# Low weight parts of the second MLP matrix: a VectorE subtraction or an adding transfer

## The chip, the cores and the metric

One core of a Trainium2 chip runs the whole kernel as one program. The metric is the device time of one execution in microseconds (us). The kernel before took 2026.47 us as the median of three runs (2026.41, 2026.47 and 3343.63 us).

## The reference, cut to what matters

Two layers of a decoder trunk are applied to 512 prompt tokens and to 8 samples of 8 tokens, 576 tokens in all. Each layer mixes a retention branch and a recurrent branch and ends with an MLP:

```
for each of DEPTH = 2 layers:
    ...                                       # norm, projections, two branches, merge, x = x + gate1 * ...
    h2 = modulated rmsnorm(x)                 # [576, 1024]
    x  = x + gate2 * (relu(h2 @ w_mlp1)^2 @ w_mlp2)    # w_mlp1 [1024, 4096], w_mlp2 [4096, 1024]
y = final rmsnorm(x)
```

All of it is float32, and the products must keep float32 accuracy.

## The kernel before, in words

**Split products.** A weight tile (128 input rows by 1024 numbers, 512 KB) arrives from HBM as `raw`. ScalarE (ACT) copies it to `weight_h` in a rounded 32-bit format; VectorE (DVE) computes `weight_l = raw - weight_h`. The activations are split in the same way. TensorE (PE) then adds three products: high by high, low by high and high by low. A tile of the second MLP matrix (and of most others) is 8 steps of k by 2 halves of the tokens by 3 products, which is 48 matmuls (`stream_tile`, line 1732).

**Slots.** There are four slots of `raw`, which SP fills by DMA in the order of the weight stream, four tiles ahead. The streamed tiles use slots 0 and 1 of `weight_h` and `weight_l` in turn: tile m uses slot m % 2, so ACT may write for tile m only when PE is done with tile m-2 (`split_second` waits for `tile_done`).

**The MLP** is walked in four quarters of 1024 hidden features (`qt` 0 to 3). Quarter 0 streams 8 tiles of the first matrix and 8 of the second. In quarters 1 to 3 the first matrix goes through a scheme of 28 smaller products (`fast_products`, `fast_high`, `fast_low`, line 2058), which use all four weight slots in units of two half tiles; then come the 8 tiles of the second matrix, m = 0 to 7. For these 48 tiles (8 tiles, 3 quarters, 2 layers) `split_second` (line 790) makes the high part and `low_second` (line 1406) the low part. Tiles 0 and 1 are split while the last products of the fast scheme run (`split_second(qt, 0)` waits for product 22 of 28, the next one for product 24). Tile m+2 is split after tile m: ACT waits for `tile_done`, DVE first adds tile m to the residual `x` (`gated_add`, lines 1384 to 1389) and then makes the low part of tile m+2. In quarter 3 of layer 0 the same two functions also split the first two tiles of layer 1's stream, as m = 8 and 9.

**Who waits for the low part.** DVE increments `l_split`. PE waits for it at the head of each tile. SP waits for it too: once tile t is split its `raw` slot is free, and SP loads tile t+4 there.

**GpSimd (POOL)** works strictly in the order written. In an MLP it squares activations in quarter 0, adds the bias of a conditioning vector (`add_bias`, in layer 0's quarters 1 and 3, at the head of the quarter), and in quarter 3 it runs `sum_squares`: for m = 0 to 6 it waits for `x` tile m and adds its squares to `qk`, 13 operations of 128x576 (lines 1620 to 1624). `squares_ready` then lets PE compute the mean square: `mean_square` (line 1759) at the head of the next layer, and `last_mean` (line 2133) at the end of the program. `last_mean(0)` stands in PE's order between the two halves of the last tile's second half. POOL issues no DMA in the kernel before.

Of the kernel before, what the change touches and what calls it, by code (L numbers as in the profile page):

```python
# [48 lines left out]
ADA_MLP = 12  # L49
# [14 lines left out]
RAW_TILES = AT_MLP + QUARTERS * 16  # L64
LAYER_TILES = AT_MLP + 16 + (QUARTERS - 1) * 8
STREAM = DEPTH * RAW_TILES + 4
FAST_ROUNDS = QUARTERS - 1
PRODUCTS = 28
UNITS = PRODUCTS // 2
# [77 lines left out]
def build(nc, stream, ada_in, x_in, c_in, small_in, fg_in, h0_in, conv_in, wrg_in, state_in, const_in,  # L147
          y_out, ret_p_out, lru_out, conv_out, ret_s_out):
    ctx = ExitStack()
    with ctx:  # L150
# [110 lines left out]
        def sem(name):  # L261
            return ctx.enter_context(nc.semaphore(name))
# [37 lines left out]
        bias_chain = sem("bias_chain")  # L300
        half_done, x_last, last_chain = sem("half_done"), sem("x_last"), sem("last_chain")
        y_done, y_rest, stored, waited = sem("y_done"), sem("y_rest"), sem("stored"), sem("waited")
        kd_rounded, kd_split, v_s_rounded, v_s_split = sem("kd_rounded"), sem("kd_split"), sem("v_s_rounded"), sem("v_s_split")
        product_done, unit_high, unit_low, sums_ready = sem("product_done"), sem("unit_high"), sem("unit_low"), sem("sums_ready")
        q1_copied, q7_copied, u2_copied = sem("q1_copied"), sem("q7_copied"), sem("u2_copied")
        c11_read, c12_read, x_read, z_done, z_cut = sem("c11_read"), sem("c12_read"), sem("x_read"), sem("z_done"), sem("z_cut")
# [91 lines left out]
        @block.sync  # L398
        def _(sp):
            def load(t, slot):  # L400
                sp.dma_start(raw[:, slot, :], stream[bass.ds(t, 1)].rearrange("o p n -> (o p) n")).then_inc(raw_loaded[slot], 16)

            def load_range(lay, first, count):

                with sp.Fori(0, count // 4) as i:
                    for j in range(4):
                        sp.wait_ge(l_split, lay * LAYER_TILES + i * 4 + (first + j + 1))
                        load(lay * RAW_TILES + i * 4 + (first + j + 4), j)

            def load_ada(n, before):  # L410

                for j in range(4):
                    sp.wait_ge(ada_used, before * 4 + j + 1)
                    sp.dma_start(ada_raw[j][:], ada_in[n * 4 + j]).then_inc(ada_loaded[j], 16)

            def load_into(n, slots, loaded):

                for j in range(4):
                    sp.dma_start(slots[j][:], ada_in[n * 4 + j]).then_inc(loaded[j], 16)

            def load_step(lay, t):
                sp.wait_ge(l_split, lay * LAYER_TILES + (t + 1))
                if t >= AT_V:
                    sp.wait_ge(tile_done, lay * LAYER_TILES + (t + 1))
                load(lay * RAW_TILES + (t + 4), t % 4)

            for n in range(ADA_PROLOGUE):
                load_into(n, first_raw[n], first_loaded[n])
            for t in (2, 3):
                load(t, t)  # L430
            sp.dma_start(tables[:], const_in[:, NFIRST:NCONST]).then_inc(tables_loaded, 16)
            for dst, src in [(fg[:], fg_in), (lru_c[:], h0_in), (conv_c[:], conv_in)]:
                sp.dma_start(dst, src).then_inc(params_loaded, 16)
            for t in range(2):
                sp.dma_start(wrg[:, t, :], wrg_in[t]).then_inc(wrg_loaded[t], 16)
            for lay in range(DEPTH):
                if lay == 0:
                    for t in range(AT_MA):
                        load_step(lay, t)
                        if t % 2 == 1 and t < 9:  # L440
                            n = ADA_PROLOGUE + t // 2
                            load_ada(n, n - 1)
                else:
                    load_range(lay, 0, AT_V)
                    for t in range(AT_V, AT_MA):
                        load_step(lay, t)
                load_range(lay, AT_MA, AT_OUT + 4 - AT_MA)
                n = ADA_JOINT[2 * lay + 1]
                sp.wait_ge(m_split, lay * KT + KT)
                load_ada(n, n - 1 - 3 * lay)  # L450
                load_into(n + 1, two_raw, two_loaded)
                load_into(n + 2, first_raw[1], first_loaded[1])
                load_into(n + 3, first_raw[2], first_loaded[2])
                load_range(lay, AT_OUT + 4, 4)
                for qt in range(QUARTERS):
                    for t in range(16):
                        if qt and t < 8:
                            sp.wait_ge(unit_low, fast_round(lay, qt) * UNITS + (3, 6, 10, 14)[t // 2])
                        else:
                            sp.wait_ge(l_split, lay * LAYER_TILES + (AT_MLP + t if qt == 0 else second_tile(qt) + t - 8) + 1)  # L460
                        load(lay * RAW_TILES + qt * 16 + (AT_MLP + t + 4), t % 4)
                        if lay == 0 and t == 0:
                            n = ADA_MLP + qt
                            load_ada(n, n - 1 if qt else ADA_JOINT[1])
                        if lay == 0 and qt == QUARTERS - 1 and t == 7:
                            sp.dma_start(tables[:], const_in[:, NFIRST:NCONST]).then_inc(tables_loaded, 16)
                        if lay == 0 and qt == QUARTERS - 1 and t == 10:
                            load_into(ADA_JOINT[2] + 2, first_raw[4], first_loaded[4])
                            load_into(ADA_JOINT[2] + 3, first_raw[3], first_loaded[3])
                            load_into(ADA_JOINT[2] + 1, two_raw, two_loaded)  # L470
# [10 lines left out]
        def _(act):  # L481
# [84 lines left out]
            for lay in range(DEPTH):  # L566
# [214 lines left out]
                def split_second(qt, m):  # L781
# [5 lines left out]
                    else:  # L787
                        act.wait_ge(tile_done, n - 1)
                    loaded_raw(r)
                    A(weight_h[:, m % 2, :], raw[:, r % 4, :], ACT.Copy).then_inc(h_split, 1)  # L790

                def high_unit(qt, u):
# [221 lines left out]
        def _(dve):  # L1014
# [104 lines left out]
            for lay in range(DEPTH):  # L1119
# [37 lines left out]
                for j in range(8):  # L1157
                    if j % 4 == 3:
# [5 lines left out]
                        V.tensor_tensor(v_half, misc[0:NB_S, half, :], v_half, ALU.add).then_inc(v_ready, 1)  # L1164
                        cols = slice(half * 512, half * 512 + 512)
                        dve.wait_ge(v_ready, lay * 2 + half + 1)
                        V.tensor_copy(v_s_hi[:, cols], v_half).then_inc(v_s_rounded, 1)
                        dve.wait_ge(v_s_rounded, lay * 2 + half + 1)
                        V.tensor_tensor(v_s_lo[:, cols], v_half, v_s_hi[:, cols].bitcast(F32), ALU.subtract).then_inc(v_s_split, 1)
                    split_l(lay, AT_V, 0, j)  # L1170

                for i in range(2):
# [34 lines left out]
                for i in range(2):  # L1207
                    for j in range(4):
# [4 lines left out]
                        if j % 2 == 0:  # L1213
# [8 lines left out]
                            dve.wait_ge(s_masked_ready, n + 1)  # L1222
                            if n:
                                dve.wait_ge(s_update_ready, n * 2)
                            V.tensor_copy(kd_hi, kd_s[0:NB_S]).then_inc(kd_rounded, 1)
                            dve.wait_ge(kd_rounded, n + 1)
                            V.tensor_tensor(kd_lo, kd_s[0:NB_S], kd_hi.bitcast(F32), ALU.subtract).then_inc(kd_split, 1)
                            if m > 3:
                                split_gated(m - 4)
                                split_gated(m - 3)  # L1230
# [222 lines left out]
                def fast_low(qt):  # L1453
# [43 lines left out]
                    add_z(2)  # L1497
                    low_unit(qt, 13)
                    low_u(2, 1)
                    low_second(qt, 0)  # L1500
                    low_second(qt, 1)
                    low_u(2, 0)
                    done_with("r5", 3)
                    dve.wait_ge(q7_copied, n * 4 + 4)
# [35 lines left out]
                for qt in range(QUARTERS):  # L1540
# [16 lines left out]
                    for m in range(7 if ends else 8):  # L1557
                        at = second_tile(qt)
                        done(lay, at, 0, m)
                        gated_add(m % 4, m, 5 * KT, lambda: copied(lay, at, 0, m), x_mlp, lay * 32 + qt * 8 + m // 4 * 4 + max(m % 4 - 1, 0))  # L1560
                        if m < 6 or (qt == QUARTERS - 1 and not ends):
                            low_second(qt, m + 2)
                        if qt == 0:
                            sum_quarters(m)
# [45 lines left out]
        def _(pool):  # L1610
# [38 lines left out]
            for lay in range(DEPTH):  # L1649
# [48 lines left out]
                for qt in range(QUARTERS):  # L1698
                    for j in range(8 if qt == 0 else 0):
                        pool.wait_ge(acc_free, lay * LAYER_TILES + (AT_MLP + j + 3))  # L1700
                        G.tensor_tensor(tmp[:, 2 + j % 2, :], tmp[:, j % 2, :], tmp[:, j % 2, :], ALU.mult).then_inc(u_ready, 1)
                        if j == 2:
                            add_bias(ADA_JOINT[2 * lay + 1] // 2 + 1)
                    if lay == 0 and qt % 2:
                        add_bias((ADA_MLP + qt) // 2)
                    if qt == QUARTERS - 1:
                        pool.wait_ge(mean_ready, lay * 2 + 2)
                        carry(pool)
# [8 lines left out]
        def _(pe):  # L1717
# [3 lines left out]

            def stream_tile(lay, off, i, j, rhs_hi, rhs_lo, ready=None, order=range(KT)):

                pe.wait_ge(l_split, lay * LAYER_TILES + i * 4 + (off + j + 1))
                pe.wait_ge(acc_free, lay * LAYER_TILES + i * 4 + (off + j + 1))

                def k_step(k, halves):
# [54 lines left out]

            def first_pair(lay, off, n):

                pe.wait_ge(l_split, lay * LAYER_TILES + off + 2)
                pe.wait_ge(acc_free, lay * LAYER_TILES + off + 2)

                def on_high(j, first):
# [27 lines left out]
            for lay in range(DEPTH):  # L1816
# [91 lines left out]
                    return last  # L1908

                for j in range(8):  # L1910
                    pe.wait_ge(l_split, lay * LAYER_TILES + (AT_V + j + 1))
                    for c in range(2):
                        v_chunk(j, c)
                    if j % 4 != 3:
# [57 lines left out]
                    last.then_inc(s_o_ready, 1)  # L1972

                def sample_updates(n, first, v_cols):
                    pe.wait_ge(kd_split, n + 1)
                    pe.wait_ge(v_s_split, lay * 2 + 2)
                    for q in range(2):
                        for c, (kd, v) in enumerate(((kd_hi, v_s_hi), (kd_hi, v_s_lo), (kd_lo, v_s_hi))):
                            for half in range(2):
# [161 lines left out]
                    last = M(misc[:, q, h * PART:(h + 1) * PART], pick[rows, :], last_rstd(h)[rows, :], start=True, stop=True)  # L2141
                last.then_inc(spread, 1)

            pe.wait_ge(l_split, DEPTH * LAYER_TILES)
            pe.wait_ge(acc_free, DEPTH * LAYER_TILES)
            last_half(0, 0, KT).then_inc(half_done, 1)
            last_half(1, 0, KT // 2)
# [128 lines left out]
```

## Time and profile before

| | |
|---|---|
| median of 3 runs | 2026.47 us |
| the profiled execution | 2027.95 us |
| its span, first to last instruction | 2026.1 us |
| PE busy in the span | 2001.9 us (99%) |
| DVE busy | 1158.3 us (57%) |
| ACT busy | 849.0 us (42%) |
| POOL busy | 182.9 us (9%) |
| mean granted TensorE clock | 0.997 |

Times are in us from the first instruction. In a list by time, a row is start, duration, engine, line, operation, output and input, and in brackets the idle time before it with what ended it. PE rows overlap, because matmuls are pipelined: the distance between starts is the pace, and the duration of one is not.

### The profile page before, as it was taken

To read this page: it belongs to the slowest core of one execution; us is meant where nothing else is said; L and a number is where in the kernel's file an instruction comes from. 1 tells how busy PE (TensorE), PEld (TensorE's weight loads), DVE (VectorE), ACT (ScalarE), POOL (GpSimd) and SP (SyncE) were. 2 spreads that over 40 slices of the span, in tenths; PEclk is the share of its full clock that TensorE was granted. 3 is DMA by queue.
4 is the path that set the end of the run, shared out by engine and by line. 5 is a ranking of instruction groups with operands and counts; after the bars stand their busy time and mean duration, and the time that the engine had idled before them with its cause. 6 is when DMAs were issued, how large, how long until landed. Compare 5 with 4: busy or idle time off the path is not lost. (4 is left out here: it accounts for less than half of the span.)

```text
span 2026.1 us, 35096 instructions
## 1 busy us (share of the span) xinstructions
PE 2001.9 (99%) x14624; PEld 1890.5 (93%) x14624; DVE 1158.3 (57%) x1814; ACT 849.0 (42%) x1151; POOL 182.9 (9%) x217
## 2 busy tenths in 40 slices
PE   6999999999999999999999999999999999999998
PEld 3869999999998999999988799999999999999998
DVE  5625566775446674646464355767735367646463
ACT  4124544665324244444431354446642333526252
POOL 0001020000022100000220011100000410000004
PEclk9999999999999999999999999999999999999999
DMA  9522243222254232323621314422222622322222
GB/s 361 187 73 100 82 164 104 84 81 76 83 202 161 74 126 94 133 78 134 264 74 63 115 58 135 141 89 81 82 83 77 255 70 84 103 69 101 84 88 105
DMA packets 79067, 233.91 MB, mean 115 GB/s; under 512 B 7376, under 2 KB 27856, under 8 KB 78544
## 3 DMA queue, kind: packets, MB, share of 16 engines
q1 hardware_dynamic: 57312, 206.99, 29.2%
q10 hardware_dynamic: 21616, 24.93, 3.8%
q8 instruction: 104, 1.70, 0.4%
q14 instruction: 35, 0.29, 0.0%
HBM read 219.80 MB, written 12.09 MB: 114 GB/s over the span
## 5 line engine op out<-in xcount | busy, mean ns | idle before, releaser
L1732 PE MATMUL acc<-h_hi,weight_h 128*128 128x288 f32 x1920 | 567.4, 298 | 0.0
L1732 PE MATMUL acc<-h_hi,weight_l 128*128 128x288 f32 x1920 | 560.3, 295 | 0.0
L1732 PE MATMUL acc<-h_lo,weight_h 128*128 128x288 f32 x1920 | 560.2, 294 | 0.0
L504 ACT ACTIVATE weight_h<-raw 128x1024 fp32r<-128x1024 f32 x188 | 199.1, 1059 | 618.0 <-PE acc L1732 515.7
L1732 PE MATMUL acc<-b_hi,weight_l 128*128 128x288 f32 x1520 | 429.5, 295 | 0.0
L1732 PE MATMUL acc<-b_hi,weight_h 128*128 128x288 f32 x1520 | 429.4, 295 | 0.0
L1732 PEld LDWEIGHTS acc<-h_hi,weight_h 128*128 128x128 f32 x1920 | 358.7, 188 | 5.3 <-issue 3.4
L1732 PEld LDWEIGHTS acc<-h_lo,weight_h 128*128 128x128 f32 x1920 | 358.5, 188 | 0.8
L1732 PEld LDWEIGHTS acc<-h_hi,weight_l 128*128 128x128 f32 x1920 | 358.3, 188 | 0.0
L1063 DVE TENSOR_TENSOR weight_l<-raw,weight_h 128x1024 fp32r<-128x1024 f32 x176 | 227.3, 1291 | 227.9 <-ACT weight_h L504 227.4
L1732 PE MATMUL acc<-b_lo,weight_h 128*128 128x288 f32 x1264 | 356.5, 294 | 0.0
L1732 PEld LDWEIGHTS acc<-b_hi,weight_h 128*128 128x128 f32 x1520 | 278.9, 188 | 2.5 <-issue 2.5
L1732 PEld LDWEIGHTS acc<-b_hi,weight_l 128*128 128x128 f32 x1520 | 278.9, 188 | 0.0
L1732 PEld LDWEIGHTS acc<-b_lo,weight_h 128*128 128x128 f32 x1264 | 231.8, 188 | 0.0
L1384 DVE SCALAR_TENSOR_TENSOR x<-acc,ada,x 128x512 f32<-128x512 f32 (+1 forms) x79 | 59.3, 751 | 245.6 <-PE acc L1732 242.3
L790 ACT ACTIVATE weight_h<-raw 128x1024 fp32r<-128x1024 f32 x50 | 52.9, 1058 | 189.9 <-PE acc L1732 189.9
L1411 DVE TENSOR_TENSOR weight_l<-raw,weight_h 128x1024 fp32r<-128x1024 f32 x84 | 102.3, 1223 | 50.3 <-ACT weight_h L806 49.9
L806 ACT ACTIVATE weight_h<-raw 128x1024 fp32r<-128x1024 f32 x84 | 88.7, 1056 | 71.0 <-PE acc L1732 38.8
L2058 PE MATMUL acc<-t_hi,weight_h 128*128 128x288 f32 x288 | 85.1, 295 | 0.0
L2058 PE MATMUL acc<-t_lo,weight_h 128*128 128x288 f32 x288 | 85.0, 295 | 0.0
L2058 PE MATMUL acc<-t_hi,weight_l 128*128 128x288 f32 x288 | 84.8, 294 | 0.0
L1406 DVE TENSOR_TENSOR weight_l<-raw,weight_h 128x1024 fp32r<-128x1024 f32 x62 | 75.9, 1225 | 12.8 <-ACT weight_h L790 12.8
(294 smaller groups left out, 3120.1 us busy)
## 6 DMA issues: line engine op xcount, KB each, us to landing
raw<-stream SPq DMA_DIRECT2D x290, 512.0 KB, 3.5
ada_raw<-ada_in SPq DMA_DIRECT2D x48, 512.0 KB, 6.3
first_raw<-ada_in SPq DMA_DIRECT2D x36, 512.0 KB, 14.4
s_s<-state_in ACTq DMA_DIRECT2D x8, 1024.0 KB, 6.9
ret_s_out<-s_s ACTq DMA_DIRECT2D x8, 1024.0 KB, 4.4
two_raw<-ada_in SPq DMA_DIRECT2D x12, 512.0 KB, 11.2
tables<-const_in SPq DMA_DIRECT2D x2, 1246.0 KB, 12.5
x<-x_in ACTq DMA_DIRECT2D x1, 2304.0 KB, 13.2
```

Source lines behind the costliest of these rows:

```text
L504: A(weight_h[:, j % 2, :], raw[:, (j + 2) % 4, :], ACT.Copy).then_inc(h_split, 1)
L790: A(weight_h[:, m % 2, :], raw[:, r % 4, :], ACT.Copy).then_inc(h_split, 1)
L806: A(unit_part(weight_h, u), unit_source(u), ACT.Copy).then_inc(unit_high, 1)
L1063: V.tensor_tensor(weight_l[:, j % 2, :], raw[:, (j + 2) % 4, :], weight_h[:, j % 2, :].bitcast(F32), ALU.subtract).then_inc(l_split, 1)
L1384: V.scalar_tensor_tensor(prompt(one(x, m)), prompt(a), gate, prompt(one(x, m)), ALU.mult, ALU.add)
L1406: V.tensor_tensor(weight_l[:, m % 2, :], raw[:, r % 4, :], weight_h[:, m % 2, :].bitcast(F32), ALU.subtract).then_inc(l_split, 1)
L1411: V.tensor_tensor(unit_part(weight_l, u), unit_source(u), unit_part(weight_h, u).bitcast(F32), ALU.subtract).then_inc(unit_low, 1)
L1732: last = M(acc[j % 2][:, half, 0:HALF], w, r[:, k, half * HALF:(half + 1) * HALF], start=(k == order[0] and n == 0), stop=(k == order[-1] ...
L2058: last = M(out, w, r[:, k, :], start=(first and k == 0 and c == 0), stop=(k == 3 and c == 2), skip_group_check=True)
```

## The change

In quarters 1 to 3 the low part of second-matrix tiles m = 0 to 7 no longer comes from DVE. ACT first writes the negated, rounded raw tile into `weight_l`, then the rounded tile into `weight_h`. POOL waits for that and issues a DMA from `raw` to `weight_l` that adds: `-round(raw) + raw`. When it has landed it increments `low_landed[m % 2]`, for which PE and SP now wait instead of `l_split`. Tiles m = 8 and 9 and all other tiles are split as before. `add_bias` in layer 0's quarters 1 and 3 moves behind the DMA of m = 4, and `sum_squares` in quarter 3 comes behind all 8 DMAs. Four semaphores of the sample branch become two, with counts adapted, to make room for the new ones.

```
+LOW_TILES = AT_MLP + 16
...
# SP, loads of the MLP
-                            sp.wait_ge(l_split, lay * LAYER_TILES + (AT_MLP + t if qt == 0 else second_tile(qt) + t - 8) + 1)
+                            if qt:
+                                sp.wait_ge(low_landed[t % 2], 16 * (fast_round(lay, qt) * 4 + (t - 8) // 2 + 1))
+                            else:
+                                sp.wait_ge(l_split, lay * LOW_TILES + AT_MLP + t + 1)
...
# ACT, split_second
                     loaded_raw(r)
+                    if m < 8:
+                        A(weight_l[:, m % 2, :], raw[:, r % 4, :], ACT.Copy, scale=-1.0)
                     A(weight_h[:, m % 2, :], raw[:, r % 4, :], ACT.Copy).then_inc(h_split, 1)
...
# DVE, fast_low and the loop over the second matrix
-                    low_second(qt, 0)
-                    low_second(qt, 1)
...
-                        if m < 6 or (qt == QUARTERS - 1 and not ends):
+                        if qt == 0 and m < 6 or m >= 6 and qt == QUARTERS - 1 and not ends:
                             low_second(qt, m + 2)
...
# POOL
-                    if lay == 0 and qt % 2:
-                        add_bias((ADA_MLP + qt) // 2)
+                    for m in range(8 if qt else 0):
+                        pool.wait_ge(h_split, lay * LAYER_TILES + second_tile(qt) + m + 1)
+                        r = lay * RAW_TILES + AT_MLP + qt * 16 + 8 + m
+                        pool.dma_start(weight_l[:, m % 2, :], raw[:, r % 4, :], accum_op=ALU.add).then_inc(low_landed[m % 2], 16)
+                        if lay == 0 and qt % 2 and m == 4:
+                            add_bias((ADA_MLP + qt) // 2)
                     if qt == QUARTERS - 1:
                         pool.wait_ge(mean_ready, lay * 2 + 2)
                         carry(pool)
                         sum_squares(...)
...
# PE, stream_tile
-                pe.wait_ge(l_split, lay * LAYER_TILES + i * 4 + (off + j + 1))
+                if off >= LOW_TILES:
+                    pe.wait_ge(low_landed[j % 2], 16 * (lay * FAST_ROUNDS * 4 + (off - LOW_TILES + j) // 2 + 1))
+                else:
+                    pe.wait_ge(l_split, lay * LOW_TILES + i * 4 + (off + j + 1))
...
# PE, last tile
-            pe.wait_ge(l_split, DEPTH * LAYER_TILES)
+            pe.wait_ge(low_landed[1], 16 * DEPTH * FAST_ROUNDS * 4)
```

## Rows read from the trace of the kernel before

**Rows 1.** The page: busy time by engine, first line of part 1.

```profile
PE 2001.9 (99%) x14624; PEld 1890.5 (93%) x14624; DVE 1158.3 (57%) x1814; ACT 849.0 (42%) x1151; POOL 182.9 (9%) x217
```

**Rows 2.** Waits of PE: line, releaser, us in total, times, longest.

```profile
PE misc L1827 <- DVE c_act L1026: 6.3, 1, 6.3
...
PE acc L1797 <- DVE h_hi L1083: 1.7, 1, 1.7
PE misc L2141 <- DVE qk L1588: 1.1, 1, 1.1
PE acc L2133 <- ACT qk L980: 0.7, 1, 0.7
```

**Rows 3.** PE by time: layer 1, quarter 3, first matmuls of tiles 0, 1, 2.

```profile
1964.52 0.43 PE L1732 MATMUL acc<-b_hi,weight_h 128*128 128x288 f32 x2
...
1970.90 0.29 PE L1732 MATMUL acc<-b_hi,weight_h 128*128 128x288 f32 x1
...
1977.27 0.29 PE L1732 MATMUL acc<-b_hi,weight_h 128*128 128x288 f32 x1
```

**Rows 4.** ACT and DVE by time: layer 1, quarter 3, splits of the second matrix.

```profile
1956.06 1.05 ACT L790 ACTIVATE weight_h<-raw 128x1024 fp32r<-128x1024 f32 x1
...
1971.10 1.06 ACT L790 ACTIVATE weight_h<-raw 128x1024 fp32r<-128x1024 f32 x1 [3.93 <-PE acc L1732]
...
1972.22 1.22 DVE L1406 TENSOR_TENSOR weight_l<-raw,weight_h 128x1024 fp32r<-128x1024 f32 x1
...
2002.90 1.06 ACT L790 ACTIVATE weight_h<-raw 128x1024 fp32r<-128x1024 f32 x1 [4.63 <-PE acc L1732]
```

**Rows 5.** ACT by time: two passes over a tile, one behind the other.

```profile
823.09 1.06 ACT L790 ACTIVATE weight_h<-raw 128x1024 fp32r<-128x1024 f32 x1 [5.30 <-PE acc L1732]
824.06 1.04 ACT L806 ACTIVATE weight_h<-raw 128x1024 fp32r<-128x1024 f32 x1
```

**Rows 6.** The page, part 6: transfers, KB each, median us from issue to landing.

```profile
raw<-stream SPq DMA_DIRECT2D x290, 512.0 KB, 3.5
...
s_s<-state_in ACTq DMA_DIRECT2D x8, 1024.0 KB, 6.9
ret_s_out<-s_s ACTq DMA_DIRECT2D x8, 1024.0 KB, 4.4
```

**Rows 7.** SP's queue by time: issue of four transfers of 512 KB.

```profile
991.70 1.94 SPq L419 DMA_DIRECT2D two_raw<-ada_in  x4
```

**Rows 8.** POOL by time: the squares, catching up in layer 0.

```profile
1002.86 1.15 POOL L1620 TENSOR_TENSOR qk<-x 128x576 f32<-128x576 f32 x1
1003.96 1.15 POOL L1622 TENSOR_TENSOR qk<-x 128x576 f32<-128x576 f32 x1
1005.19 1.44 POOL L1624 TENSOR_TENSOR qk<-qk 128x576 f32<-128x576 f32 x1
1006.70 1.15 POOL L1622 TENSOR_TENSOR qk<-x 128x576 f32<-128x576 f32 x1
1007.93 2.44 POOL L1624 TENSOR_TENSOR qk<-qk 128x576 f32<-128x576 f32 x1
```

**Rows 9.** POOL by time: the last squares of layer 0 and of layer 1.

```profile
1028.47 1.43 POOL L1624 TENSOR_TENSOR qk<-qk 128x576 f32<-128x576 f32 x1
...
2011.78 1.43 POOL L1624 TENSOR_TENSOR qk<-qk 128x576 f32<-128x576 f32 x1
```

**Rows 10.** PE by time: first matmuls that need the squares, both layers.

```profile
1033.16 0.71 PE L1759 MATMUL misc<-qk,const 128*64 128x288 f32 x4
...
2013.91 0.46 PE L2133 MATMUL acc<-qk,const 128*32 128x72 f32 x16
```

**Rows 11.** ACT by time: first split behind tile 5 in layer 0, quarter 3.

```profile
1018.71 1.06 ACT L790 ACTIVATE weight_h<-raw 128x1024 fp32r<-128x1024 f32 x1 [4.69 <-PE acc L1732]
```

**Rows 12.** The chain that ended last, at the head of layer 1.

```profile
1046.09 3.99 DVE h_lo L1097 x6
```

**Rows 13.** Windows near the program's start: engines' busy time, PE clock, DMA share, GB/s.

```profile
38.00:40.00 2.00, 1.45 (x8) 1.49 (x9) 1.87 (x4) 2.00 (x4) 0.00 (x0) 0.80 1.08 383
40.00:42.00 2.00, 2.00 (x11) 2.00 (x10) 2.00 (x4) 2.00 (x5) 0.00 (x0) 0.50 1.04 407
```

**Rows 14.** PE by time, at the two clocks, near the program's start.

```profile
41.00 0.68 PE L1797 MATMUL acc<-h_hi,weight_h 128*128 128x288 f32 x2
41.48 0.68 PE L1797 MATMUL acc<-h_hi,weight_l 128*128 128x288 f32 x2
...
43.06 0.42 PE L1797 MATMUL acc<-h_hi,weight_l 128*128 128x288 f32 x2
43.32 0.43 PE L1797 MATMUL acc<-h_hi,weight_h 128*128 128x288 f32 x2
```

**Rows 15.** Windows of one tile each: layer 0, quarter 3, columns as in rows 13.

```profile
999.20:1006.00 6.80, 6.80 (x54) 6.80 (x53) 2.28 (x5) 2.16 (x4) 4.87 (x7) 1.00 1.02 411
```

More of the change, by code:

```diff
@@ L302, in build @@
         y_done, y_rest, stored, waited = sem("y_done"), sem("y_rest"), sem("stored"), sem("waited")
-        kd_rounded, kd_split, v_s_rounded, v_s_split = sem("kd_rounded"), sem("kd_split"), sem("v_s_rounded"), sem("v_s_split")
+        low_landed = [sem(f"low_landed{n}") for n in range(2)]
+        sample_rounded, sample_split = sem("sample_rounded"), sem("sample_split")
         product_done, unit_high, unit_low, sums_ready = sem("product_done"), sem("unit_high"), sem("unit_low"), sem("sums_ready")
@@ L406, in load_range @@
                     for j in range(4):
-                        sp.wait_ge(l_split, lay * LAYER_TILES + i * 4 + (first + j + 1))
+                        sp.wait_ge(l_split, lay * LOW_TILES + i * 4 + (first + j + 1))
                         load(lay * RAW_TILES + i * 4 + (first + j + 4), j)
@@ L421, in load_step @@
             def load_step(lay, t):
-                sp.wait_ge(l_split, lay * LAYER_TILES + (t + 1))
+                sp.wait_ge(l_split, lay * LOW_TILES + (t + 1))
                 if t >= AT_V:
@@ L1166, in _ @@
                         dve.wait_ge(v_ready, lay * 2 + half + 1)
-                        V.tensor_copy(v_s_hi[:, cols], v_half).then_inc(v_s_rounded, 1)
-                        dve.wait_ge(v_s_rounded, lay * 2 + half + 1)
-                        V.tensor_tensor(v_s_lo[:, cols], v_half, v_s_hi[:, cols].bitcast(F32), ALU.subtract).then_inc(v_s_split, 1)
+                        V.tensor_copy(v_s_hi[:, cols], v_half).then_inc(sample_rounded, 1)
+                        dve.wait_ge(sample_rounded, lay * 6 + half + 1)
+                        V.tensor_tensor(v_s_lo[:, cols], v_half, v_s_hi[:, cols].bitcast(F32), ALU.subtract).then_inc(sample_split, 1)
                     split_l(lay, AT_V, 0, j)
@@ L1224, in _ @@
                                 dve.wait_ge(s_update_ready, n * 2)
-                            V.tensor_copy(kd_hi, kd_s[0:NB_S]).then_inc(kd_rounded, 1)
-                            dve.wait_ge(kd_rounded, n + 1)
-                            V.tensor_tensor(kd_lo, kd_s[0:NB_S], kd_hi.bitcast(F32), ALU.subtract).then_inc(kd_split, 1)
+                            V.tensor_copy(kd_hi, kd_s[0:NB_S]).then_inc(sample_rounded, 1)
+                            dve.wait_ge(sample_rounded, lay * 6 + 2 + h + 1)
+                            V.tensor_tensor(kd_lo, kd_s[0:NB_S], kd_hi.bitcast(F32), ALU.subtract).then_inc(sample_split, 1)
                             if m > 3:
@@ L1783, in first_pair @@
             def first_pair(lay, off, n):
-                pe.wait_ge(l_split, lay * LAYER_TILES + off + 2)
+                pe.wait_ge(l_split, lay * LOW_TILES + off + 2)
                 pe.wait_ge(acc_free, lay * LAYER_TILES + off + 2)
@@ L1910, in _ @@
                 for j in range(8):
-                    pe.wait_ge(l_split, lay * LAYER_TILES + (AT_V + j + 1))
+                    pe.wait_ge(l_split, lay * LOW_TILES + (AT_V + j + 1))
                     for c in range(2):
@@ L1974, in sample_updates @@
                 def sample_updates(n, first, v_cols):
-                    pe.wait_ge(kd_split, n + 1)
-                    pe.wait_ge(v_s_split, lay * 2 + 2)
+                    pe.wait_ge(sample_split, lay * 6 + 2 + n % 4 + 1)
                     for q in range(2):
```

## The prediction

> **What bounds the kernel now.** I read the page first: PE is busy for 2001.9 of 2026.1 us, DVE for 1158.3 and POOL for 182.9 [rows 1]. Next the waits of PE. Every wait listed there belongs to the start of the program or to its last norm; not one is for a low part of a weight tile [rows 2]. So the span is PE's own work plus the few places where a norm holds it up, and an engine that gets less to do gives nothing back unless PE waits for it. Third, PE by time in the stretch that the change touches: tiles 0, 1 and 2 of the second matrix start at 1964.52, 1970.90 and 1977.27, so a tile takes 6.37 us [rows 3].
>
> **What is removed.** DVE loses 48 subtractions of 1.22 us, 59 us of its work [rows 4]. How late did PE need them? ACT starts the split of tile 2 at 1971.10, DVE ends the low part at 1972.22 + 1.22 = 1973.44, and PE starts tile 2 at 1977.27 [rows 3, 4]. The low part lies finished for 3.8 us. Removing it gains nothing.
>
> **What is added, per tile.** The new chain for tile m+2, from the moment ACT sees tile m done:
> - two ACT passes in place of one: the second starts 0.97 us after the first and takes 1.06 [rows 5], so 2.03;
> - the hand-over to POOL, about 0.05 (I take it small, as ACT to DVE is), so POOL can issue at 1971.10 + 2.08 = 1973.2;
> - POOL's issue and the transfer itself, together D;
> - PE's wake-up, 0.1 as an estimate.
>
> From 1973.2 to 1977.27 there are 4.1 us, less the wake-up 4.0. So PE waits s = D - 4.0 when D is longer, and nothing otherwise. D decides the case, and the trace of before does not show it: POOL issues no DMA there, and no DMA adds.
>
> **Bounds for D.** Issue: SP needs 1.94 / 4 = 0.5 us per transfer of this size [rows 7]; POOL's 128x576 operations take 1.15 [rows 8]. I take 0.5 to 1.1, and 0.5 for the sum. Transfer: the plain 512 KB load lands in 3.5 us [rows 6], and an adding one cannot well be shorter, since it must read 512 KB of raw and 512 KB of the negated part. Two plain transfers that read 1024 KB land in 4.4 us (from SBUF) and 6.9 us (into SBUF) [rows 6]. These are the nearest rows by bytes read, one by its source and one by its destination, and I see no ground to prefer either, so I take the middle, 5.65. D is then 6.15, with ends 0.5 + 3.5 = 4.0 and 1.1 + 6.9 = 8.0. A gain from D itself is excluded: PE waited for none of these parts.
>
> The Trainium skill, "DMA: Bandwidth & Descriptors", section "Anatomy of one DMA — SWDGE (gpsimd) path", gives for a DMA issued by GpSimd about 2.0 us plus bytes over 436 GB/s, 3.2 us for 512 KB; by this D would be under 4.0 and the waits for tiles would drop out of the sum, which leaves 22 us. The same page's section on bandwidth measured from GpSimd gives 6.15 us for 1 MB without the issue, which speaks against the change; with it, and 0.5 for the issue, the sum would be 67 us. No run here shows either yet.
>
> **The tiles' waits.** Slots alternate, so the waits do not add up tile by tile. If tile 2 starts s late, tile 3's chain (begun at the end of tile 1, which was not late) ends one tile time after tile 2's began, just when PE ends tile 2. So there is one wait per pair of tiles: tiles 2, 4 and 6 wait, 3, 5 and 7 do not. That is 3 x 3 quarters x 2 layers = 18 waits. With s = 6.15 - 4.0 = 2.15: **18 x 2.15 = 38.7 us**. Tile 0 is split ahead: ACT starts at 1956.06, so its low part lands at 1956.06 + 2.08 + 6.15 + 0.1 = 1964.4, and PE wants it at 1964.52 [rows 3, 4]. Hidden by a hair; at D = 8.0 it would cost 1.7 us six times, 10 us. Tile 1 has a tile time more.
>
> **POOL's order.** This is the second cost, and it does not depend on D being long. `sum_squares` in quarter 3 ran along with the tiles; now it stands behind the DMA of tile 7, which POOL can issue only when ACT has split tile 7, after tile 5 is done. One m costs 1006.70 - 1003.96 = 2.74 us when POOL catches up without a pause, the first 1.1, so all seven take 1.1 + 6 x 2.74 = 17.5 us [rows 8].
> - End of the program: ACT sees tile 5 done at 2002.90 [rows 4]. Squares start at 2002.90 + 2.08 + 0.5 = 2005.5 and end at 2023.0; before they ended at 2011.78 + 1.43 = 2013.2 [rows 9]. PE wants them at 2013.91 [rows 10], now 2.15 later because of tile 6's wait, 2016.1. The wait is **7.0 us**, and nothing hides it: the final norm is the end of the program.
> - Head of layer 1: tile 5 is done at 1018.71 [rows 11], squares start at 1021.3 and need 17.5 plus about 2.0, because DVE's work on SBUF beside them lengthens one (2.44 for 1.44 in the same rows 8) and DVE still splits two tiles there. They end at 1040.8; PE wants them at 1033.16 + 2.15 = 1035.3 [rows 10]. The wait is **5.5 us**. The norm behind it ends in DVE's rows on the chain that ended last [rows 12], so it is paid in full.
>
> **The clock.** After a stretch in which PE had little to do, the trace shows a granted clock of 0.80 and 0.50 of full (0.50 is the 1.2 GHz level) from 38 to 42 us [rows 13], and pairs of matmuls that start 0.48 us apart for 0.26 afterwards [rows 14]. Some 7 pairs lie in it, 1.5 us. Two such idle stretches are new, so I add **2 x 2 = 4 us**.
>
> **Contention.** In layer 0's quarter 3 the DMA engines are full (share 1.02, 411 GB/s) while 16 conditioning tiles come in [rows 15]. An adding transfer there shares them: its 1 MB takes 2.6 us more at that rate. One pair is sure to be hit: **3 us**.
>
> **Edits that cost nothing.** ACT's 48 extra passes: ACT is idle 3.9 to 5.3 us before each split from tile 2 on [rows 4, 5]; for tiles 0 and 1 they push later roundings back by up to 1 us, of which I leave **1 us** over six rounds. SP waits for the landing instead of the subtraction, some 5 us later, and the loads queued behind that wait follow; a raw tile is wanted three tiles, 19 us, after it is asked for, and lands in 3.5 [rows 6]. `add_bias` behind DMA 4 takes about 2 us on POOL and is done before DMA 5 is due, 6.4 us after DMA 4. The merged semaphores carry the same order.
>
> **Sum.** 38.7 + 7.0 + 5.5 + 4 + 3 + 1 = 59.2 us. As a rule, 16 s + 24.7, since a late tile 6 takes s off both waits for the squares. On the profiled execution (2027.95 us; 1.85 of it outside the span) that gives 2087; on the median, which is 1.5 lower, **2086 us**. A measurement of this kernel tells about 2%, 40.5 us, from no change; by the rule that is s = 1.0, D = 5.0.
>
> **Rivals.**
> 1. *The transfer fits* (the other side). If D comes out at its lower end, 4.0, or below, PE never waits for a low part, and what is left is POOL's order: 9.1 + 7.6 without tile 6's delay, plus 4 for the clock and 1 for ACT: 22 us, **2048**, not measurably slower. It decides from D = 5.0 down. For it speaks the plain load's 3.5 us; against it that the bytes read are twice as many. The rule of about 3.2 us in the Trainium skill (page and section above) is this case.
> 2. *The adding is serial.* If the DMA engines read the second operand only after the first, the transfer may take twice the 5.65, D = 11.8, s = 7.8: 18 x 7.8 = 140, tile 0 another 6 x 5.5 = 33, the squares' waits nearly gone (1), and 8 for the rest: **2209**. Nothing in the trace speaks for or against, since no row shows an adding DMA.
> 3. *DVE's relief pays.* If PE's pace hung on DVE anywhere near, 59 us of freed DVE time would show. Against it: no wait of PE names a low part [rows 2]. Faster by over 2% would need 40 us that no row shows.
>
> **How the numbers follow.** My forecast (D from 5.0 to 8.0; 41 to about 100 us with tile 0's 10) gets 0.57, rival 1 with all D below 5.0 gets 0.31, rival 2 with all D above 8.0 gets 0.10, rival 3 0.02. So faster 0.02, same 0.31, slower 0.67. The forecast's own range is 2067 to 2128. For 8 in 10 the range must take in rival 1 down to its lower end (17 us of POOL's order without the clock's 4 and ACT's 1: 2043, and a little less) and a piece of rival 2: 2041 to 2140.
>
> **What the profile after will show.** Right: PE waits for the adding DMA at tiles 2, 4 and 6 of these quarters, about 2 us each, 18 in all; POOL's squares start behind tile 5 of quarter 3; `last_mean` and `mean_square` wait for POOL 5 to 9 us each; DVE 59 us less busy, ACT some 50 more. Wrong if the adding transfer lands in under 4 or over 8 us after ACT's second pass, if waits come at every tile (then POOL or the DMA queue paces them, not the slots), or if POOL's issue itself takes microseconds: then the squares start later still.

## The result, and the profile after

The changed kernel takes **2080.6 us** (median of 4 runs), the kernel before 2026.7 in the same runs: a ratio of 1.0266, 95% interval 1.025 to 1.0282. It is slower by 53.9 us; 59 were forecast. The total came out close, but in part by luck: its terms were wrong in both directions, and the experiments below are mostly about these.

The page of the changed kernel, with the span and part 1, answers to [rows 1]:

```profile
span 2080.5 us, 35140 instructions
...
PE 2017.0 (97%) x14624; PEld 1897.4 (91%) x14624; DVE 1104.9 (53%) x1766; ACT 894.4 (43%) x1199; POOL 216.6 (10%) x265
```

DVE is 53 us less busy, ACT 45 more, and the span is 54.4 longer: the relief is off the path. PE's waits tell where the time went; they answer to [rows 2]:

```profile
PE acc L1744 <- DMA weight_l<-raw: 20.5, 19, 4.6
PE acc L2144 <- POOLq L1631: 8.6, 1, 8.6
PE misc L1771 <- POOLq L1631: 7.6, 1, 7.6
...
PE acc L1744 <- ACT tmp L853: 1.4, 1, 1.4
```

Three of these are new: 19 waits for the adding transfer and the two waits for POOL's squares, at the end of the program (L2144) and at the head of layer 1 (L1771). They make 36.7 us of the 54.4. The chain that ended last shows one of the first kind and the whole of the last wait (start, length, what):

```profile
2017.13 0.03 ACT weight_l L796
...
2018.10 1.05 ACT weight_h L797
2019.15 0.48 issue
2019.63 5.26 DMA weight_l<-raw
2024.89 0.04 issue
2024.93 12.99 PE acc L1744 x96
...
2047.61 0.86 POOL weight_l L1712
2048.47 1.18 POOL qk L1625
...
2064.41 1.41 POOL qk L1629
...
2066.91 3.18 PE acc L2132 x12
```

Read from the top, in layer 1's quarter 3: tile 3 is split from 2017.13, POOL issues at 2019.63, the transfer lands at 2024.89 and PE starts. Then tiles 3 and 4 run without a wait between them (12.99 us). Below, the squares begin only behind the issue for tile 7 at 2047.61 and end at 2065.8, as forecast; PE's piece behind them has 12 matmuls in 3.18 us, at half the clock (last of the windows below).

The transfer itself, in parts 5 and 6 of the page (busy, mean ns of one; KB each, median us to landing):

```profile
L1712 POOL DMA_DIRECT2D weight_l<-raw x48 | 41.8, 870 | 645.8 <-ACT weight_h L797 645.8
...
weight_l<-raw POOLq DMA_DIRECT2D x48, 512.0 KB, 4.7
```

Issue on POOL takes 0.87 us, and from the start of the issue to the landing, D, there are 4.5 us when little else moves: 18 of the 30 transfers for tiles 2 to 7 outside layer 0's quarter 3 took 4.49 to 4.56. In that quarter the four for tiles 3 to 6, beside the conditioning loads, took 8.4 to 10.7. One undisturbed chain, tile 2 of layer 1's quarter 3, from the start of tile 1 on PE to that of tile 2:

```profile
2010.58 0.29 PE L1744 MATMUL acc<-b_hi,weight_h 128*128 128x288 f32 x1
2010.78 1.06 ACT L796 ACTIVATE weight_l<-raw 128x1024 fp32r<-128x1024 f32 x1 [4.13 <-PE acc L1744]
2011.74 1.04 ACT L797 ACTIVATE weight_h<-raw 128x1024 fp32r<-128x1024 f32 x1
2013.08 0.87 POOL L1712 DMA_DIRECT2D weight_l<-raw  x1 [11.15 <-ACT weight_h L797]
2017.62 0.40 PE L1744 MATMUL acc<-b_hi,weight_h 128*128 128x288 f32 x1 [0.52 <-DMA weight_l<-raw]
```

Two of PE's waits in layer 0's quarter 3 are the longest of the 19. In them, and in the two waits for the squares, the granted clock falls to 0.50, and it stays there for a while after PE goes on. PE by time, and windows of four stretches at 1.2 GHz that the kernel before does not have (busy time of PE, PEld, DVE, ACT, POOL, then clock, DMA share, GB/s):

```profile
1010.69 0.61 PE L1744 MATMUL acc<-b_hi,weight_h 128*128 128x288 f32 x1 [4.44 <-DMA weight_l<-raw]
...
1030.40 0.61 PE L1744 MATMUL acc<-b_hi,weight_h 128*128 128x288 f32 x1 [4.61 <-DMA weight_l<-raw]
```

```profile
1008.60:1015.40 6.80, 4.71 (x19) 4.71 (x20) 0.00 (x0) 0.35 (x1) 1.74 (x5) 0.50 1.04 330
1029.00:1035.90 6.90, 5.50 (x23) 5.50 (x24) 0.00 (x0) 0.00 (x0) 0.01 (x1) 0.51 1.04 327
1059.80:1066.60 6.80, 4.02 (x20) 1.31 (x24) 1.25 (x1) 1.79 (x3) 2.54 (x2) 0.50 0.00 0
2059.90:2070.10 10.20, 4.12 (x32) 3.38 (x32) 0.60 (x1) 1.19 (x3) 5.59 (x5) 0.50 0.01 2
```

How far PE is behind the kernel before, by the starts of its matmuls in both traces (at the end, by the span), grows like this: 0.4 us up to the first of these quarters; 16.6 in the five quarters outside layer 0's quarter 3; **16.7** in that one quarter; **9.6** at the head of layer 1; **11.1** at the end. Sum 54.4. By the same starts, PE loses 2.1, 2.6, 1.8 and 1.7 us behind the four waits, while the clock is low.

### The profile page after: what moved, and what is told of

The parts are those of the page before. It is cut to its first block and busy times, and to the rows that moved or that the text cites. A ratio compares the mean times of both kernels' runs of the same rounds, so it can differ in the third digit from the quotient of the medians.

```text
span 2080.5 us, 35140 instructions
## 1 busy us (share of the span) xinstructions
PE 2017.0 (97%) x14624; PEld 1897.4 (91%) x14624; DVE 1104.9 (53%) x1766; ACT 894.4 (43%) x1199; POOL 216.6 (10%) x265
## 5 line engine op out<-in xcount | busy, mean ns | idle before, releaser
L509 ACT ACTIVATE weight_h<-raw 128x1024 fp32r<-128x1024 f32 x188 | 199.1, 1059 | 617.8 <-PE acc L1744 515.6
L1744 PE MATMUL acc<-b_hi,weight_h 128*128 128x288 f32 x1520 | 434.2, 298 | 22.0 <-DMA weight_l<-raw 20.5
L1070 DVE TENSOR_TENSOR weight_l<-raw,weight_h 128x1024 fp32r<-128x1024 f32 x176 | 227.3, 1291 | 228.1 <-ACT weight_h L509 227.6
L1418 DVE TENSOR_TENSOR weight_l<-raw,weight_h 128x1024 fp32r<-128x1024 f32 x84 | 102.3, 1223 | 57.7 <-ACT weight_h L813 57.3
L796 ACT ACTIVATE weight_l<-raw 128x1024 fp32r<-128x1024 f32 x48 | 50.7, 1057 | 181.6 <-PE acc L1744 181.6
L813 ACT ACTIVATE weight_h<-raw 128x1024 fp32r<-128x1024 f32 x84 | 88.7, 1056 | 71.5 <-PE acc L1744 40.1
L1712 POOL DMA_DIRECT2D weight_l<-raw x48 | 41.8, 870 | 645.8 <-ACT weight_h L797 645.8
```

What stands on the lines that cost most here:

```text
L509: A(weight_h[:, j % 2, :], raw[:, (j + 2) % 4, :], ACT.Copy).then_inc(h_split, 1)
L796: A(weight_l[:, m % 2, :], raw[:, r % 4, :], ACT.Copy, scale=-1.0)
L813: A(unit_part(weight_h, u), unit_source(u), ACT.Copy).then_inc(unit_high, 1)
L1070: V.tensor_tensor(weight_l[:, j % 2, :], raw[:, (j + 2) % 4, :], weight_h[:, j % 2, :].bitcast(F32), ALU.subtract).then_inc(l_split, 1)
L1418: V.tensor_tensor(unit_part(weight_l, u), unit_source(u), unit_part(weight_h, u).bitcast(F32), ALU.subtract).then_inc(unit_low, 1)
L1712: pool.dma_start(weight_l[:, m % 2, :], raw[:, r % 4, :], accum_op=ALU.add).then_inc(low_landed[m % 2], 16)
```

## The experiments

Each starts from the changed kernel (2080.6), unless the text says otherwise. Times are medians, with the ratio to the kernel before, run beside them. That kernel took 2026.4 us beside experiments 1, 2, 3 and 7, 2027.7 beside 4, 5, 6 and 8, and 2027.3 beside 9 and 10, so a difference between two of these times is good to about 1 us.

**1. The squares between the transfers.** POOL squares x's tile m as soon as it has issued the transfer for tile m+2, not behind all eight.

```
-                    for m in range(8 if qt else 0):
+                    def add_low(m):
...
+                        def x_tile(m):
+                            for n in range(3) if m == 0 else (m + 2,):
+                                if n < 8:
+                                    add_low(n)
+                            pool.wait_ge(x_mlp, lay * 32 + qt * 8 + m + 1 + 1)
+                        sum_squares(x_tile, (2 * lay + 1) * 13)
```

> The changed kernel with one edit: in quarter 3 POOL adds the squares of tile m right after it has issued the adding DMA of tile m+2, not after all eight DMAs. Theory A (the squares' place in POOL's order costs 9.6 us at the head of layer 1 and 11.1 us at the end, read from the shift of PE between the two traces): both go, 2080.6 - 20.7 = 2060, between 2057 and 2064; PE's waits for POOL are gone. Theory B (the squares were late because the tiles were, and POOL, now busy with 2.7 us of squares before each DMA, issues the DMAs later): the wait moves to the tiles, 2074 to 2082.

Measured: 2061.3 us, 1.0173 [1.0156, 1.019], 19.3 less. Both waits for POOL are gone from PE's list, while the waits for transfers stay:

```profile
PE acc L1757 <- DMA weight_l<-raw: 20.0, 18, 4.9
```

**2. The same order in the kernel before.** No transfers at all; POOL of the kernel before only starts the squares when ACT has split tile 7.

> The kernel before with one wait added: in quarter 3 POOL starts the squares only when ACT has split tile 7, as in the changed kernel, but without any adding DMA; low parts stay on VectorE. Theory A: PE waits 6 to 9 us for POOL at the head of layer 1 and 8 to 10 at the end, and each stretch at the slow clock adds 2: 2026.5 + 18 to 21, so 2044 to 2048. Theory B (POOL's order costs only with late tiles): below 2032.

Measured: 2047.0 us, 1.0101 [1.0084, 1.0118], 20.5 more than before, with both waits back:

```profile
PE acc L2134 <- POOLq L1626: 8.5, 1, 8.5
PE misc L1760 <- POOLq L1626: 7.3, 1, 7.3
```

Undone and done alone, POOL's order costs 19 to 21 us: 16 of waits, the rest mostly the slower clock behind them (1.8 and 1.7 us by PE's starts above). It does not need the transfers.

**3. A third pass on ACT.** For tiles 2 to 7, a further copy of the raw tile into a PSUM buffer that nobody reads then, between the two passes.

```
+                    if 2 <= m < 8:
+                        act.wait_ge(h_split, n)
+                        A(misc[:, 0:2, :], raw[:, r % 4, :].rearrange(...), ACT.Copy)
```

> The changed kernel with a third ACT pass over the raw tile (into PSUM, its result unused) before the pass that releases POOL, for tiles 2 to 7 of quarters 1 to 3, 36 tiles: each chain is 0.95 us longer. Theory A (a wait is paid once per pair of tiles, since a late even tile gives the next odd one its time back): 9 pairs in layer 1 and some 6 to 8 in layer 0, 15 to 17 times 0.95 = 14 to 16, 2094 to 2098. Theory B (each tile pays for its own chain): up to 36 x 0.95 = 34, 2108 to 2115. Theory C (the chain is not what PE waits for): 2081.

Measured: 2099.3 us, 1.0358, 18.7 more. That is about one pass for each of 18 waits (18 x 1.0), not the 36 of a wait at every tile. It is 1.3 us above A's range; the waits are now 24, so some tiles that just made it before wait too:

```profile
PE acc L1747 <- DMA weight_l<-raw: 35.4, 24, 5.4
```

**4. The negation on VectorE.** ACT is left with one pass.

```
-                    if m < 8:
-                        A(weight_l[:, m % 2, :], raw[:, r % 4, :], ACT.Copy, scale=-1.0)
...
+                    V.tensor_scalar(weight_l[:, m % 2, :], raw[:, r % 4, :], -1.0, None, ALU.mult).then_inc(strip_ready, 1)
...
+                        pool.wait_ge(strip_ready, fast_round(lay, qt) * 8 + m + 1)
```

> The changed kernel (2080.6 us) with the first of ScalarE's two passes given to VectorE: it writes the negated raw tile while ScalarE writes the high part, so that the adding transfer waits for one pass of about 1.05 us, not for two. Theory A, each wait is the chain (start of the first pass to landing) less the tile that covers it: the quiet chain of 7.04 us falls by about 1.0 to 6.0, under the 6.36 of a tile, so the five quiet quarters' 16.6 us fall to 2 to 5 (those transfers that took over 5.2 us are left), and the quarter under the conditioning loads gains 3 to 6 of its 16.7: 2062 to 2068 us. Theory B, the passes are not on the path (the transfer waits for the buffer that the loads and TensorE hold, or TensorE for the transfers' own rate): 2078 to 2083 us.

Measured: 2068.5 us, 1.0202 [1.0185, 1.0219], 12.1 less, half a microsecond above A's range. DVE's pass takes 0.71 us beside ACT's 1.06, and 7 waits are left, the longest of them beside the conditioning loads:

```profile
PE acc L1757 <- DMA weight_l<-raw: 10.1, 7, 3.5
...
L1421 DVE TENSOR_SCALAR weight_l<-raw 128x1024 fp32r<-128x1024 f32 x48 | 33.9, 706 | 172.8 <-PE acc L1757 163.2
```

Experiments 3 and 4 move the same pass in and out of the chain, by 18.7 and -12.1. It is unequal because the chain exceeds a tile by only 0.68 us; taking 1.0 away cannot give back more than that for each undisturbed wait.

**5. Copying for adding.** The transfer writes the raw tile over the negated high part; the subtraction is left out. Bytes moved in, queue and waits are the same. The edit also takes the destination as plain F32 (`bitcast`), where the adding transfer writes the rounded format, so a conversion on the way, if there is one, goes with the addition; no run tells the two apart.

```
-                        pool.dma_start(weight_l[:, m % 2, :], raw[:, r % 4, :], accum_op=ALU.add)...
+                        pool.dma_start(weight_l[:, m % 2, :].bitcast(F32), raw[:, r % 4, :])...
```

> The changed kernel with the transfer copying the raw tile instead of adding it to the negated high part: same bytes, queue, issue, waits and number of transfers. It leaves out the subtraction, so the low part becomes the raw tile itself. Theory A, the read, addition and write back is what makes a transfer 4.5 us from issue to landing (a raw load takes 3.5 from SP): the transfer falls to 3.5 to 3.9 us, the quiet chain to 6.0 to 6.4, the waits of the five quiet quarters go, and the time is 2062 to 2069 us. Theory B, adding costs nothing beside copying, and the 4.5 us are the queue's own: transfers still 4.4 to 4.6 us, time 2079 to 2082 us.

Measured: 2058.1 us, 1.0152 [1.0135, 1.0169], 22.5 less, more than A asked for. Issue and landing are both shorter (compare 870 ns and 4.7 us above), and outside layer 0's quarter 3 the tiles step by 6.36 us, with one exception; 5 waits are left:

```profile
PE acc L1744 <- DMA weight_l<-raw: 6.0, 5, 1.7
...
L1712 POOL DMA_DIRECT2D weight_l<-raw x48 | 25.7, 536 | 636.6 <-ACT weight_h L797 636.6
weight_l<-raw POOLq DMA_DIRECT2D x48, 512.0 KB, 2.9
```

So the same bytes copied take 2.85 us undisturbed, added 4.5: adding, with the rounded destination, costs 1.65 us, 0.33 of it in POOL's issue.

**6. Small raw loads.** SP's loads at the landings are cut to an eighth of their columns.

```
+                        if qt and t >= 8:
+                            sp.dma_start(raw[:, t % 4, 0:128], stream[...][:, 0:128])...
```

> The changed kernel with the raw loads that SP issues at the landings (tiles 8 to 15 of quarters 1 to 3) cut to an eighth of their columns, 64 KB for 512; seven eighths of each of those weight tiles stay those of an earlier load, so that part of the weights is left out. Theory A, the adding transfers of 4.9 to 5.6 us are those that share the queues' engines with a raw load: nearly all quiet ones take 4.5 us, the five quiet quarters lose 10 to 12 us and not 16.6, and the time is 2073 to 2077 us. Theory B, the spread in the transfers has nothing to do with these loads: 2079 to 2082 us, with transfers over 4.9 us still there.

Measured: 2080.7 us, 1.026 [1.0243, 1.0277]: no change, theory A is refuted. In the trace PE gains 2 us by the last tile, which the time does not show. What does lengthen the transfers stands in the last section.

**7. The conditioning loads spread.** Sixteen loads of 512 KB, in one burst behind the landing of the third tile (t = 10), are issued three behind each landing from there on.

```
-                        if lay == 0 and qt == QUARTERS - 1 and t == 10:
+                        if lay == 0 and qt == QUARTERS - 1 and t >= 10:
...
+                            for k in range((t - 10) * 3, min((t - 9) * 3, 16)):
```

> The changed kernel with one edit: the 16 conditioning loads of 512 KB that SP issued in one go behind tile 2 of layer 0's quarter 3 are issued three at a time behind tiles 2 to 7. Same bytes, same work. Theory A (of the 16.7 us that this quarter loses, some 13 are adding DMAs that share the DMA engines with these loads, 8 to 11 us each for 4.5, and the slow clock behind the two waits): the quarter loses 3 to 6 us, 2067 to 2071. Theory B (the contention term of the prediction, 3 us, was right and the quarter's loss is the chain of splits): 2077 to 2081.

Measured: 2078.0 us, 1.0253. Theory A's 2067 to 2071 is missed. The trace says why this does not settle it for B: three loads and a raw load behind a landing are still 2 MB beside the next transfer, and the first of them took 9.5 us. The edit had not removed the collision that it was to test. So:

**8. The loads behind the quarter.** All sixteen behind the landing of tile 7, the group that PE asks for first in front.

```
-                        if lay == 0 and qt == QUARTERS - 1 and t == 10:
+                        if lay == 0 and qt == QUARTERS - 1 and t == 15:
+                            load_ada(ADA_JOINT[2], ADA_JOINT[2] - 1)
...
```

> The changed kernel with the 16 conditioning loads of layer 0's last quarter issued behind the landing of its last tile, not behind that of its third (the first group first, since TensorE asks for it first). Theory A, these loads share the DMA engines with the adding transfers and stretch four of them to 8.4 to 10.7 us: the transfers go back to 4.5 to 5.6 us, the quarter's tiles 2 to 7 to steps of 6.4 to 7.5 us, the slow clock behind its waits goes, tile 7 starts some 12 us sooner, and the 8.4 MB that land within about 20 us cost at most 2 at the head of layer 1, where TensorE waits for the squares anyway: 2066 to 2071 us. Theory B, the quarter loses its time to something else that stands in it (POOL's bias addition, the tables' load, the slower clock): 2078 to 2083 us.

Measured: 2068.6 us, 1.0204 [1.0187, 1.0221], 12.0 less, as A had it. The transfers for tiles 3 to 7 of this quarter take 4.55, 4.49, 4.55, 5.13 and 4.56 us, for 10.71, 9.36, 8.5, 8.36 and 4.56 in the changed kernel. The addition of the bias on POOL (L1645, L1648), theory B's other suspect, is still there behind a transfer's issue:

```profile
1006.41 0.86 POOL L1712 DMA_DIRECT2D weight_l<-raw  x1 [7.36 <-ACT weight_h L797]
1006.98 0.64 POOL L1645 TENSOR_TENSOR ada<-ada_row,small 128x72 f32<-128x72 f32 x1
1007.69 1.15 POOL L1648 TENSOR_TENSOR ada<-ada,ada_row 128x72 f32<-128x72 f32 x3
1013.27 0.88 POOL L1712 DMA_DIRECT2D weight_l<-raw  x1 [4.43 <-ACT weight_h L797]
```

With the loads away there are 18 waits, as many as the pair rule says, of 11.9 / 18 = 0.66 us on average:

```profile
PE acc L1744 <- DMA weight_l<-raw: 11.9, 18, 1.7
```

**9 and 10. Edits together.** First the squares and the negation (experiments 1 and 4), then these with the sixteen loads and the tables' load behind the quarter.

> The changed kernel with the squares between the adding transfers and the negation on VectorE, the conditioning and tables' loads left where they are. Theory A, the gains of the single edits add up: 2080.6 - 19.3 - 12.1 = 2049.2, so 2046 to 2052 us, with the 7 to 10 us transfers beside the loads still there. Theory B, a square on POOL holds up a transfer that is ready sooner: 2053 to 2060 us.

Measured: 2047.0 us, 1.0101 [1.0085, 1.0116]: the two gains add up, to 2 us.

> The changed kernel with three of the earlier edits together: the squares between the adding transfers in POOL's order, the negation on VectorE, the 16 conditioning loads behind the landing of the quarter's last tile; and the tables' load behind them too (it stood beside the transfers of that quarter's tiles 0 and 1, which took 7.7 and 6.9 us). Theory A, the parts of the loss are separate waits, so that the gains of the single edits (19.3, 12.1 and 12.0 us) add up, less 1 to 3 that two of them share in that quarter, and 1.6 for the tables: from 2080.6 to 2034 to 2041 us, so that within 0.4 to 0.8% of the kernel before, and nothing below it, since TensorE then waits for almost nothing that it did not wait for before. Theory B, the edits get in each other's way (a square of some 2.9 us on POOL now stands ahead of a transfer that could start 1 us sooner): 2042 to 2055 us.

Measured: 2044.3 us, 1.0084 [1.007, 1.0098], only 2.7 below the last, and outside A's range. Not for B's reason: in the quarter itself PE is back to within 1 us of the kernel before. But now nothing is late at the head of layer 1 except these loads. The chain that ended last runs through them, where the kernel before has only DVE's rows [rows 12]; the window beside it (columns as above) has the DMA engines full:

```profile
1034.64 0.04 issue
1034.68 15.80 DMA first_raw<-ada_in
1050.49 0.04 issue
1050.53 1.05 PE misc L1864 x4
```

```profile
1027.00:1048.00 21.00, 19.07 (x110) 8.17 (x108) 9.36 (x14) 6.58 (x11) 5.08 (x6) 1.00 1.02 404
```

From the start of layer 1's conditioning to its first weight tile PE falls 9.3 us further behind. In experiment 8 this cost was not to be seen, since PE stood there for the squares anyway (6.0 us at the matmul that [rows 10] shows for the kernel before). So most of the 12.0 us of experiment 8 cannot be had together with the gain of experiment 1: 8.4 MB at some 400 GB/s are 21 us of all DMA engines, and none of the three places tried for them (in the quarter in a burst, spread over it, behind it) is free, where in the kernel before the tile loop has no transfer that PE waits for at once. No version here reaches the kernel before.

## Why the prediction was right, step by step

**The bound and the relief.** Right. PE waited for no low part, and DVE's 53 us less brought nothing.

**D, the transfer.** Mis-sized: 6.15 taken, 4.5 measured. The issue is longer than the 0.5 of the sum (0.87, inside its bounds), the transfer behind it 3.65, and so near the lower end, the plain load's 3.5 [rows 6], not in the middle of the two 1 MB transfers. The choice of the middle was the error: what adding costs over a copy is 1.65 us in all (experiment 5, with the rounded destination).

The Trainium skill, "DMA: Bandwidth & Descriptors", section "Anatomy of one DMA — SWDGE (gpsimd) path", has about 2.0 us plus bytes over 436 GB/s, 3.2 us for 512 KB; the copying transfer's 2.85 is near it, the adding one's 4.5 is not, and the measurement decides.

**The chain and the cover.** The hand-over to POOL was taken at 0.05; POOL starts some 0.3 to 0.5 us behind the second pass. In the chain shown above, from the start of tile 1 on PE to that of tile 2: 0.20 to ACT's first pass, 2.00 for both passes, 0.30 for the hand-over, 4.50 for D and 0.04 to PE, 7.04 in all, less the 6.36 of a tile is s = 0.68, where 2.15 was forecast. The list of waits has 0.52 for this one, counted from the end of the last matmul. The 19 us for a third pass agree with a chain that is just too long; experiment 8's mean of 0.66 mixes such waits with those behind longer transfers.

**One wait per pair.** Right in number, by luck: 19 waits, 18 forecast; 18 with the conditioning loads away. A quarter has two or three of them in layer 0 and four in layer 1, not three at tiles 2, 4 and 6. Layer 0 has fewer because 16 conditioning matmuls stand behind tile 1, as in the kernel before (its quarter 1, the 16 matmuls and the start of tile 2; tile 1 starts at 886.63):

```profile
893.08 1.92 PE L1827 MATMUL misc<-ada_raw,c_act 128*32 128x512 f32 x16
894.93 0.40 PE L1732 MATMUL acc<-b_hi,weight_h 128*128 128x288 f32 x1
```

Tile 2 is due 8.30 us behind tile 1 there, longer than the chain, and never waits. Layer 1 has more because behind a transfer of about 5 us or more the next tile can wait too, as at tiles 2 and 3 of the last quarter (starts at 2017.62 and 2024.93, 7.3 us apart). The term 18 x 2.15 = 38.7 should have been 18 x 0.68 = 12. The five quarters without the loads measured 16.6, not 15 x 0.68 = 10.2; the rest has two sources in the trace, transfers over 4.6 us (12 of 30) and some 0.1 us that a tile behind a wait takes longer (6.46 for 6.36).

**Contention.** Mis-sized the other way: 3 us for one pair, by bandwidth alone. The quarter lost 16.7 us, of which 12.0 go with the loads. Four transfers were stretched by 3.9 to 6.2 us each, two waits of 4.4 and 4.6 us followed, and the clock stood at 0.50 for 6.8 us about the end of each. That one pair would be hit was wrong: the burst stood beside the transfers of four tiles, 3 to 6. And the price of a shared transfer is not its own bytes at the full rate, 2.6 us.

**POOL's order.** Right in mechanism, place and nearly in size: 7.6 and 8.6 us of waits for 5.5 and 7.0, and experiments 1 and 2 put the whole, clock included, at 19.3 and 20.5 for 16.5 forecast. Most of the shortfall comes from s: with 0.68 for 2.15 the prediction's own sums give 7.0 and 8.5. The clock's part, 4 us, is 3.1 in experiment 1 (19.3 less the 16.2 of waits) and 3.5 by PE's starts.

**ACT and SP.** ACT's extra passes at tiles 0 and 1: 1 us allowed. PE's one wait at a tile 0 (1.4 us, layer 0's quarter 3) stayed when the sixteen loads went (experiment 8) and when ACT lost its extra pass (4, 1.6 us), and was gone when the tables' load went too (10), beside which the transfers for tiles 0 and 1 took 7.7 and 6.9 us; so it is contention again, not ACT's time. SP's later loads: PE waits for none, but that a raw tile is wanted 19 us after it is asked for does not hold for DVE, which sums raw tiles of the first matrix and now waits for them seven times, up to 3.3 us, as it never did before:

```profile
DVE raw L1433 <- DMA raw<-stream: 15.3, 7, 3.3
```

Smaller loads did not change the time (experiment 6), though its trace has up to 2 us; no run gave SP its old, earlier loads back.

**The rivals.** By D alone this was rival 1's half, which began at 5.0: the rule 16 s + 24.7 gives 35.6 us for s = 0.68, or 2062, not measurably slower. The verdict came out on the forecast's side because contention was worth 12 us more than allowed and the quiet waits 6 more than the rule has. By place, the five quiet quarters cost 16.6 us for 32.3 forecast (15 x 2.15), layer 0's quarter 3 16.7 for 9.5, POOL's order with its clock 20.7 for 16.5, and the rest 0.4 for 1: the mechanisms were right, and the closeness of the sum is luck. Slips of the working itself (7.0 for 6.9, 24.7 for 24.8, an upper end of 2128 where 2026.5 and 100 make 2126.5) change nothing. The adding is not serial (4.5, not 11.8), so rival 2 is refuted; rival 3 too.

## What to carry over

A transfer that takes an engine's place in a tile loop has to fit its whole chain (passes, hand-over, issue, landing) under one tile's time, and from there on it shares the DMA engines with every load that was free before; look for the bursts first. Work that stands behind a new wait in an in-order queue is late by as much as the last of these waits, and here such work on POOL cost more than the transfers in the quiet quarters. A cost removed at one wait counts only when no later wait was hiding the same work: edits that save 12 us alone can save 3 together.

## What the runs showed of the hardware that was not expected

**Adding is dearer than copying, in the issue too:** 4.5 us and 0.87 us of POOL's issue for 512 KB within SBUF, 2.85 and 0.53 as a copy into plain F32.

**Long transfers with one packet of the instruction queue beside them.** In experiment 6, the six transfers for tiles 2 to 7 (outside layer 0's quarter 3) within which one 16 KB packet of the queue "q8 instruction" began took 4.97 to 6.13 us; the 24 others 4.49 to 4.78. Two neighbours there, each in the window from issue to landing (queue: packets, MB, share of 16 engines):

```profile
q0 software_dynamic: 144, 0.52, 53.0%
q8 instruction: 1, 0.02, 1.2%
issues: line engine op xcount, KB each, median us to landing
weight_l<-raw POOLq DMA_DIRECT2D x1, 512.0 KB, 5.3
```

```profile
q0 software_dynamic: 144, 0.52, 61.6%
issues: line engine op xcount, KB each, median us to landing
weight_l<-raw POOLq DMA_DIRECT2D x1, 512.0 KB, 4.5
```

In the changed kernel 9 of the 30 had such a packet and took 4.98 to 5.60; three had none, but 0.46 MB or more of raw loads beside them (4.82 to 5.13). That a packet of 1.2% of the engines' time costs 0.5 to 1.6 us is not shown: no run moved it, a longer transfer also has more time in which a packet can begin, and in three of the six it began only 4.49 to 4.67 us after the issue, when an undisturbed transfer lands.
